# A second leg with its own order of gathered dots, activation and down-row sums

## What was changed

The order of the second leg comes from tables of its own, `DOTS_SECOND` and `MIX_SECOND`; its `turnover` is 1 in place of 4. All other legs keep theirs: the helpers now take the leg's number `g` and not the block's `b`, so every call to them changes in that argument and in nothing else.

```diff
+DOTS_SECOND = {"start": 5, "projected": [0, 34, 40, 45], "states": 54, "gated": 58, "scored": 61,
+               "picked": [61 + (r + 1) * 3 // 16 for r in range(16)], "heads": [64 + (h + 1) * 14 // 8 for h in range(8)],
+               "values": 85, "x1": 86, "queries": 97, "routing": [103, 108, 113, 117, 120, 122, 124]}
...
+MIX_SECOND = dict(MIX, picked=16, heads=[16, 16, 16, 17, 18, 19, 20, 21], values=22, x1=23, h2=24, queries=[25, 26], routing=30)
...
-def turnover(b):
-    return 1 if is_first(b) else 4
+def turnover(g):
+    return 1 if g % NB == 0 or g == 1 else 4
...
-def dots_by(b, stage, i=None):
-    n = (DOTS_FIRST if is_first(b) else DOTS)[stage]
+def dots_by(g, stage, i=None):
+    n = (DOTS_FIRST if g % NB == 0 else DOTS_SECOND if g == 1 else DOTS)[stage]
...
-def mix_by(b, stage, i=None):
-    n = (MIX_FIRST if is_first(b) else MIX)[stage]
+def mix_by(g, stage, i=None):
+    n = (MIX_FIRST if g % NB == 0 else MIX_SECOND if g == 1 else MIX)[stage]
...
-                    gathered(dots_by(b, "projected", 1))
+                    gathered(dots_by(g, "projected", 1))
...
-                        if u is not None and h == turnover(b):
+                        if u is not None and h == turnover(g):
                             activate(0)
```

More of the change, by code:

```diff
@@ L447, in leg @@
                     a.activation(pr[:, 512:1536], xs[:, :], ACT.Square, accum_out=col(SS1)).then_inc(S["ss1"], 1)
-                    columns(mix_by(b, "start"))
+                    columns(mix_by(g, "start"))
                     if g == 0:
@@ L464, in leg @@
                         if n < 3:
-                            columns(mix_by(b, "projected", n))
+                            columns(mix_by(g, "projected", n))
                     copy(kiT_all[:, bass.ds(b * T, T)], pj[1][:, 128:256], "ki_cached")
@@ L473, in leg @@
                             late_copied(LATE0 + i)
-                    columns(mix_by(b, "states"))
+                    columns(mix_by(g, "states"))
                     a.wait_ge(S["ckvT_ps"], 1)
@@ L486, in leg @@
                     a.activation(wk[:, 256:512], wk[:, 256:512], ACT.Tanh, scale=GELU_S).then_inc(S["glu_th"], 1)
-                    columns(mix_by(b, "gated"))
+                    columns(mix_by(g, "gated"))
                     a.wait_ge(S["z_ps"], 1)
@@ L508, in leg @@
                                          scale=AHD ** -0.5 / SLOPES[2 * i + n]).then_inc(S["qa_sb"], 1)
-                    columns(mix_by(b, "picked"))
+                    columns(mix_by(g, "picked"))
                     def evac_p(h):
@@ L532, in leg @@
                             evac_p(h - 1)
-                        if u is not None and h == turnover(b) + 2:
+                        if u is not None and h == turnover(g) + 2:
                             turned(0, pj[0][:, 0:128])
-                        columns(mix_by(b, "heads", h))
-                        if u is not None and h == turnover(b):
+                        columns(mix_by(g, "heads", h))
+                        if u is not None and h == turnover(g):
                             squashed(0)
@@ L543, in leg @@
                         late_load(a, 3)
-                    columns(mix_by(b, "values"))
+                    columns(mix_by(g, "values"))
                     a.wait_ge(S["x1_ready"], 2)
-                    columns(mix_by(b, "x1"))
+                    columns(mix_by(g, "x1"))
                     a.activation(hT[:, :], xs[:, :], ACT.Square, accum_out=col(SS2)).then_inc(S["ss2"], 1)
@@ L550, in leg @@
                         late_copied(1)
-                    columns(mix_by(b, "h2"))
+                    columns(mix_by(g, "h2"))
                     if g == 0:
@@ L559, in leg @@
                         late_moved(1)
-                    columns(mix_by(b, "queries", 0))
+                    columns(mix_by(g, "queries", 0))
                     for n in range(2):
@@ L567, in leg @@
                                 copy(hh[:, i * 512:(i + 1) * 512], pw[:, i * 512:(i + 1) * 512], "hh_sb")
-                            columns(mix_by(b, "queries", 1))
+                            columns(mix_by(g, "queries", 1))
                     for _ in range(2):
-                        columns(mix_by(b, "routing"))
+                        columns(mix_by(g, "routing"))
                     if g == 0:
@@ L720, in leg @@
                             modulation(m)
-                    mix(mix_by(b, "start"))
+                    mix(mix_by(g, "start"))
                     t.wait_ge(S["h_ready"], 1)
@@ L749, in leg @@
                         late_parts(LATE0)
-                    mix(mix_by(b, "projected", 0))
+                    mix(mix_by(g, "projected", 0))
                     wt = weights()
@@ L774, in leg @@
                         t.wait_ge(S["proj_sb"], 1)
-                    mix(mix_by(b, "projected", 1))
+                    mix(mix_by(g, "projected", 1))
                     if not is_first(b):
@@ L786, in leg @@
                         late_parts(LATE0 + 2)
-                    mix(mix_by(b, "projected", 2))
+                    mix(mix_by(g, "projected", 2))
                     wt = weights()
@@ L796, in leg @@
                         late_sums(LATE0 + 2)
-                    mix(mix_by(b, "projected", 3))
+                    mix(mix_by(g, "projected", 3))
                     if is_first(b):
@@ L826, in leg @@
                         late_parts(LATE0 + 4)
-                    mix(mix_by(b, "states"))
+                    mix(mix_by(g, "states"))
                     t.wait_ge(S["vn_ready"], 1)
@@ L843, in leg @@
                         late_sums(LATE0 + 4)
-                    mix(mix_by(b, "gated"))
+                    mix(mix_by(g, "gated"))
                     t.wait_ge(S["yg_ready"], 1)
@@ L876, in leg @@
                         mm.then_inc(S["qa_ps"], 1)
-                    mix(mix_by(b, "picked"))
+                    mix(mix_by(g, "picked"))
                     if b > 0:
@@ L912, in leg @@
                             turned_p(h - 1)
-                        if u is not None and h == turnover(b) + 2:
+                        if u is not None and h == turnover(g) + 2:
                             t.wait_ge(S["pt_sb"], h)
                             weights_turned(pj[0][:, 0:128], 0)
-                        mix(mix_by(b, "heads", h))
+                        mix(mix_by(g, "heads", h))
                     values(AH - 2)
@@ L924, in leg @@
                     mm.then_inc(S["yc_ps"], 1)
-                    mix(mix_by(b, "values"))
+                    mix(mix_by(g, "values"))
                     t.wait_ge(S["yc_sb"], 1)
@@ L935, in leg @@
                         late_parts(0)
-                    mix(mix_by(b, "x1"))
+                    mix(mix_by(g, "x1"))
                     t.wait_ge(S["h2_ready"], 1)
@@ L944, in leg @@
                         late_sums(0)
-                    mix(mix_by(b, "h2"))
+                    mix(mix_by(g, "h2"))
                     t.wait_ge(S["h2T_sb"], 8)
@@ L968, in leg @@
                                 turn(pw[:, k * 128:(k + 1) * 128], hT[:, k * 128:(k + 1) * 128], "hh_ps" if k % 4 == 3 else None)
-                        mix(mix_by(b, "queries", n))
+                        mix(mix_by(g, "queries", n))
                     t.wait_ge(S["pq_sb"], 2)
@@ L976, in leg @@
                             late_sums(m)
-                    mix(mix_by(b, "routing"))
+                    mix(mix_by(g, "routing"))
                 if not mixers:
@@ L1119, in discretised @@
                         v.wait_ge(S["params"], 16)
-                    gathered(dots_by(b, "prepared", 0))
-                    gathered(dots_by(b, "prepared", 1))
+                    gathered(dots_by(g, "prepared", 0))
+                    gathered(dots_by(g, "prepared", 1))
                     are, aim, ldt = (raw[:, 256 + 8 * i:264 + 8 * i] for i in range(3))
@@ L1128, in discretised @@
                     exp8(mag, sm8(6), -87.0, 88.0)
-                    gathered(dots_by(b, "prepared", 2))
+                    gathered(dots_by(g, "prepared", 2))
                     th, n, mq, r, r2 = sm8(7), sm8(8), sm8(9), sm8(10), sm8(11)
@@ L1151, in discretised @@
                         link(v.tensor_scalar(cs, cs, c, None, ALU.add))
-                    gathered(dots_by(b, "prepared", 3))
+                    gathered(dots_by(g, "prepared", 3))
                     link(v.tensor_scalar(mq, n, 0.25, None, ALU.mult))
@@ L1168, in discretised @@
                     link(v.tensor_tensor(ci, t1, t2, ALU.add))
-                    gathered(dots_by(b, "prepared", 4))
+                    gathered(dots_by(g, "prepared", 4))
                     return mag, lre, aim, cr, ci, t1, t2
@@ L1192, in parameters @@
                         if n in (16, 64):
-                            gathered(dots_by(b, "prepared", 5 + (n == 64)))
-                    gathered(dots_by(b, "prepared", 7))
```

(44 more changed lines are left out.)

## What the kernel has to compute

```python
def peer_ffn(h, w_q, sub_k1, sub_k2, peer_u, peer_v):
    ...
    def block_fn(args):
        hx, e, g = args
        act = jax.nn.gelu(jnp.einsum('tkd,td->tk', peer_u[e], hx))
        return jnp.einsum('tk,tkd->td', g * act, peer_v[e])
...
for l in range(DEPTH):
    h = rms_norm(x, norm1_g[l]) * (1.0 + sc1) + sh1
    proj = h @ w_in[l]
    y_a = ssm_mixer(...)
    y_b = gmlp_mixer(...)
    y_c = dsa_mixer(...)
    mix = jnp.concatenate([y_a, y_b, y_c], axis=-1)
    x = x + g1 * (mix @ w_out[l])
    h = rms_norm(x, norm2_g[l]) * (1.0 + sc2) + sh2
    x = x + g2 * peer_ffn(h, w_q[l], k1[l], k2[l], peer_u[l], peer_v[l])
```

## Baseline

| | before |
| --- | --- |
| time, median of 3 runs | 3678.61 us (3651.56 to 3689.17) |
| time of the profiled execution | 3687.57 us |
| its span | 3685.7 us |
| DVE busy | 2183.1 us (59%) |
| POOL busy | 1943.7 us (53%) |
| PE busy | 1819.7 us (49%) |
| gathered rows, share of the 16 DMA engines | 76.2% |
| the second leg in the trace | about 233 to 621 us |

### One profiled run, no edit

How to read it: one execution, slowest core, us unless ns; L and a number is a source line. 1 busy time by engine, 2 the same in 40 slices (tenths; PEclk the granted TensorE clock), 3 DMA queues, 4 the chain that set the end, 5 groups by cost and what they waited for, 6 DMA issues and landing times.

```text
span 3685.7 us, 30934 instructions
## 1 busy us (share of the span) xinstructions
PE 1819.7 (49%) x10458; PEld 951.2 (26%) x10458; DVE 2183.1 (59%) x5828; ACT 276.2 (7%) x795; POOL 1943.7 (53%) x2067
## 2 busy tenths in 40 slices
PE   6857353746446462433626455265634546233335
PEld 4535230413123230221304123041413223000001
DVE  5267758575658647754475755757565774754430
ACT  1211100001000100001100010001100010000000
POOL 0022556465555555435654565546655555566664
PEclk8777675867667685666868676586756768555657
DMA  6777899899989998878988899888998989899998
GB/s 243 314 282 303 308 409 362 340 345 367 378 311 371 339 400 328 323 277 333 395 333 354 329 352 405 331 342 338 377 382 307 353 322 360 331 374 362 373 368 311
DMA packets 311970, 1265.38 MB, mean 343 GB/s; under 512 B 34917, under 2 KB 35197, under 8 KB 301318
## 3 DMA queue, kind: packets, MB, share of 16 engines
q0 software_dynamic: 294912, 1073.87, 76.2%
q1 hardware_dynamic: 14598, 157.29, 10.6%
q10 hardware_dynamic: 2304, 32.25, 2.1%
HBM read 1259.07 MB, written 4.21 MB: 343 GB/s over the span
## 4 chain that ended last, share of the span: by engine, by line
DVE 35%; PE 17%; another core or an unknown queue 17%; issue 14%; DMA 7%; POOL 7%; ACT 2%; SPq 0%; DVEq 0%; ACTq 0%; POOLq 0%
DVE ringU L1033 16%; PE py L629 4%; PE pj L733 4%; POOL ringV L305 4%; PE pj L931 3%; POOL ringU L294 3%; DMA ringV<-in_peer_v,idxP 2%; DMA ringU<-in_peer_u,idx_g 2%; DVE wk L1398 2%; DVE idx_w L1397 1%; DMA ringU<-in_peer_u,idx_w 1%; DVE pr L1466 1%; DMA wring<-in_w_mod 1%; DVE pr L1457 1%
## 5 line engine op out<-in xcount | busy, mean ns | idle before, releaser
L1033 DVE CUSTOM_DVE_ANT_0 ringU<-ringU,h2p 128x1024 f32<-128x1024 f32 x1024 | 1208.4, 1217 | 470.8 <-DMA ringU<-in_peer_u,idx_g 307.0
L305 POOL DMA_INDIRECT ringV<-in_peer_v,idxP x994 | 946.2, 952 | 807.7 <-PE py L629 375.9
L629 PE MATMUL py<-ringV,wm 128*32 128x512 f32 x3976 | 771.1, 870 | 895.1 <-DMA ringV<-in_peer_v,idxP 659.8
L294 POOL DMA_INDIRECT ringU<-in_peer_u,idx_g x944 | 889.5, 942 | 591.8 <-DVE acts L1033 328.8
L629 PEld LDWEIGHTS py<-ringV,wm 128*32 128x32 f32 x3976 | 154.5, 140 | 1386.9 <-issue 1371.6
L733 PE MATMUL pj<-hT,wring 128*128 128x128 f32 (+1 forms) x2560 | 329.8, 293 | 134.7 <-ACT hT L424 109.2
L733 PEld LDWEIGHTS pj<-hT,wring 128*128 128x128 f32 (+1 forms) x2560 | 317.8, 202 | 161.5 <-ACT hT L424 114.6
L294 POOL DMA_INDIRECT ringU<-in_peer_u,idx_w x80 | 75.1, 939 | 309.5 <-DVE gate_w L1544 227.4
L931 PE MATMUL pj<-wring,mixT 128*128 128x512 f32 x256 | 125.2, 651 | 38.5 <-issue 27.6
L902 PE MATMUL pj<-hT,ckv_all 128*128 128x128 f32 x320 | 68.8, 362 | 118.0 <-issue 80.0
L1304 DVE TENSOR_TENSOR wk<-pw,cosT 128x512 f32<-128x512 f32 x16 | 11.1, 691 | 194.5 <-remote 150.0
(11 more groups left out here) (322 smaller groups left out, 2146.0 us busy)
## 6 DMA issues: line engine op xcount, KB each, us to landing
wring<-in_w_in SPq DMA_DIRECT2D x24, 2048.0 KB
wring<-in_w_out SPq DMA_DIRECT2D x16, 2048.0 KB
wring<-in_peer_w_q SPq DMA_DIRECT2D x16, 2048.0 KB
wring<-in_w_mod SPq DMA_DIRECT2D x10, 2048.0 KB
ringV<-in_w_mod ACTq DMA_DIRECT2D x10, 2048.0 KB, 11.7
ringV<-in_peer_v,idxP POOLq DMA_INDIRECT x994
ringU<-in_peer_u,idx_g POOLq DMA_INDIRECT x944
ringU<-in_w_mod ACTq DMA_DIRECT2D x4, 2048.0 KB, 12.4
```

What stands on the lines that cost most here:

```text
L294: pool.indirect_dma_start(out=buf[:, :], out_offset=None, in_=ux, in_offset=bass.IndirectOffsetOnAxis(ap=idx[:, k:k + 1], axis=0),).then_i ...
L305: pool.indirect_dma_start(out=buf[:, :], out_offset=None, in_=vx, in_offset=bass.IndirectOffsetOnAxis(ap=idx[:, at:at + 1], axis=0),).then ...
L629: mm = t.matmul(py[32 * j:32 * j + 32, c * 512:(c + 1) * 512], wm[e % 2][:, at:at + 32], summed(4 * m + j)[0][:, c * 512:(c + 1) * 512], s ...
L1033: v.tensor_tensor_reduce(out=buf[:, :], in0=buf[:, :], in1=h2p[:, :], scale=1.0, scalar=0.0, op0=ALU.mult, op1=ALU.add, accum_out=acts[:, ...
```

## Timing with the edit

Slower: a run takes 0.68% more time than it did.

Over 38 runs each, the kernel before took 3668.07 us and the changed kernel 3694.25 us (medians); the ratio is 1.0068, 95% interval 1.0051 to 1.0084. The change made the kernel about 25 us slower (0.68%).

What follows compares the result with a forecast made beforehand. In the second leg, VectorE's wait for the first projection, then VectorE's work, then full DMA engines were taken as limits. Gains of 10 to 14 us by the heads and 6 to 8 behind made 16 to 22: 3660 us, range 3632 to 3686.

Steps and rivals of the forecast that it cites:

- The step that failed: Second leg, before the first projection is through TensorE: twenty dots of about 1.2 us, 24 us, move into VectorE's 27.9 us idle.
- The price in bytes: Early dots' rows, 10.5 MB, take 25 us even at 413 GB/s; VectorE leaves its 34th dot 6 to 10 us late.
- The prediction's own sum: By the end of the heads: 18 to 20 us earlier, less 6 to 10 us late rows, given as 10 to 14.
- The gain by the end of the heads: Selection loses seven dots, heads twelve; VectorE would end the heads 18 to 20 us earlier if the rows came in time.
- A shorter stretch at full DMA pace: Behind the heads: 16 down rows (8.4 MB, 20 us) go before 444 us, so the full stretch shortens by 6 to 8 us.
- the forecast gain of 16 to 22 us: Whole kernel: the gain left by the end of the heads plus the shorter full DMA stretch, 16 to 22 us faster.
- The way to the other side: Early rows hold up weights of projections and late modulation; TensorE slips 25 us, end about 3690 us; slower by over 1%: 0.03.
- A time within 1%: Whole kernel: time within 1% of the kernel before, chance 0.84; faster by over 1% had 0.13, slower 0.03.

## Afterwards

### Why the prediction was wrong

**Main cause.** GpSimd issues row fetches without a break while TensorE works through the first projection of the second leg, and after some 36 matmuls there TensorE's matmuls go out only one in 0.7 to 2.1 us, until shortly after the fetches end. The 20 dots that the change takes early release 20 fetches into that place. So the state-space inputs, which every later stage of the mixer needs, came 24.8 us later (78.8 us after the leg's start in place of 54.0). With these 20 fetches left out, the rest of the change kept, they came at 50.2 us and the kernel was level with the one before (ratio 1.0003, interval 0.9982 to 1.0025). With the fetches kept and their rows cut to 128 bytes, so that nearly as many bytes were saved, they came at 77.9 us and the kernel was slower by 0.62% (0.33 to 0.90). With 20 fetches of 128 bytes added to the kernel before, and nothing else, they came at 77.7 us and the kernel was slower by 0.64% (0.40 to 0.88), as much as by the change itself (0.68%, 0.51 to 0.84).

**The step that failed.** The prediction put twenty dots into a stretch of 27.9 us in which VectorE stood idle for the first projection. That they fit was right: the 34th dot ended 55 us after the leg's start. That the stretch would be used up by them was wrong, since its end moved with them: VectorE still stood idle for 23.8 us behind them. The dots were priced on VectorE and in bytes, and what they release on GpSimd, and so on TensorE, was put at nothing: it was 24.8 us.

**The price in bytes.** The prediction had VectorE 6 to 10 us late with the early dots, as their rows would come at the pace of the DMA engines. It was 1 us late. The delay that came has nothing to do with bytes: with the 20 rows cut to 128 bytes the DMA engines moved 11 GB/s in the stretch and the inputs were as late (77.9 us). The prediction's own sum has a slip here: 18 to 20 us less 6 to 10 leaves 8 to 14 us, and not 10 to 14.

**The gain by the end of the heads.** The prediction had 18 to 20 us there, for the dots that leave the selection and the heads. The selection did get shorter, from its first pick to its end 19.5 us in place of 27.5 (seven dots fewer). The heads took 6.5 us more, though twelve dots left them: TensorE now has sums of down rows between the heads and waits for their rows, 80.0 us in the leg in place of 52.3, and VectorE stands idle for 20.2 us before the last head. That these sums are the reason is read from the waits; no run took them out alone. With the early dots taken back and only the later half of the new order kept (the activation at the second head, the down-row sums from the fourth), the kernel was slower by 1.01% (0.64 to 1.38), so this half is no gain by itself.

**A shorter stretch at full DMA pace.** The prediction counted 6 to 8 us from the stretch behind the heads, where the DMA engines were full, as 16 down rows would have gone before it. From the residual product to the key scores it took 66.9 us in place of 54.5, at 316 GB/s in place of 409. There TensorE stood behind down rows, and then its projection of the queries had the same gaps as the first projection, beside fetches without a break: 34.6 us in place of 20.2. So the later half, too, lost time to fetches beside a projection. In sum: 24.8 us lost up to the state-space inputs, 7 given back by all later stages, 17.8 us in the leg of that profile. Even without the first gaps the forecast gain of 16 to 22 us did not come: with the 20 fetches left out, and 10.5 MB less to move, the kernel was only level.

**The way to the other side.** The prediction named one: the early rows hold up weights, TensorE slips by 25 us, the end comes at 3690 us. The size was close (24.8 us; 3694 us), but by luck, as its cause was another. A time within 1%, to which the prediction gave 0.84, came true on the side that it had not forecast. Late weights can't make these gaps: they stand inside a projection whose weights are one landed tile, and they are the same with the DMA engines 7% busy.

**Still open.** What the fetches and TensorE's instructions share was not found: whether it is GpSimd's work of issuing them or the handling of their many small packets was not separated, and the profile gives the gaps no name but "issue". Also open is how much of the later half's cost lies in the sums between the heads.

### What to carry to other kernels

Before filling an engine's idle time with work that frees buffers, ask what the freed buffers start, and on which engine: here each dot of 1.2 us on VectorE let GpSimd issue a fetch, and the 20 fetches delayed TensorE by 24.8 us, about as much each. Gaps called "issue" between matmuls that wait for nothing are worth laying beside GpSimd's timeline. A cheap trial is to add such fetches to the old kernel, where nothing else can be blamed.

### What the runs showed of the hardware

While GpSimd issued indirect DMAs back to back (0.94 us each, one every 1.25 us), TensorE's stream of 128x128 f32 matmuls ran on without a break for 34 to 40 of them and then fell to about one in 0.7 to 2.8 us; it recovered 2.4 to 4.1 us after the end of the last fetch. Fetches beside a projection don't always do this: in the kernel before, 64 matmuls passed in 10.1 us beside a run of eight fetches that had 3.2 us of rest before it and 4.7 us behind it. The Trainium skill, on its page "SBUF — State Buffer", in the section "Who interferes with whom", says that DMA never contends with a compute engine. For the moving of the bytes the runs agree: with 11 GB/s beside them the gaps were the same as with 358 (the changed kernel, 280 to 304 us). They add that fetches issued back to back by GpSimd do hold TensorE up, with hardly any bytes to move.
